# Another order of VectorE's work in the passes of a projection interleaved with neighbourhood attention

## What was changed

In each pass of VectorE's loop over the tiles of odd_in, the split of the next tile goes first, ahead of the maxima; the modulation goes ahead of the normalisation; and the mask of a head pair is no longer added in passes 0 to 4 but in the pass of its first unit, just ahead of that unit's maximum (passes 3, 5, 7, 9, 10, 12, 13 and 14, as `UNITS_AT` has it).

```diff
-        MASK_AT = {0: (0, 1), 1: (2, 3), 2: (4, 5), 3: (6,), 4: (7,)}
...
             for t in range(s.tiles):
                 now = UNITS_AT.get(t, ())
+                split(s.n0 + t + 1)
+                for u in now:
+                    if u == 0:
+                        dve.wait_ge(ld_nab, 12 * 16)
+                    if u % 2 == 0:
+                        masked(u // 2)
                 if now:
                     dve.wait_ge(na.scored, now[-1] + 1)
                 for u in now:
                     maxes(na, u)
-                split(s.n0 + t + 1)
-                if t == 0:
-                    dve.wait_ge(ld_nab, 12 * 16)
-                for g in MASK_AT.get(t, ()):
-                    masked(g)
+                modulation_of(s, t, t % PER, t // PER, najunk)
                 for u in now:
                     normalise(na, u)
-                modulation_of(s, t, t % PER, t // PER, najunk)
                 if t in GATE_DONE:
                     gated(GATE_DONE[t])
```

## What the kernel has to compute

```python
def odd_mixer(h, w_in, w_out, rpb):
    B, S, _ = h.shape
    proj = h @ w_in                              # 1024 -> 4096
    q, k, v, g = jnp.split(proj, 4, axis=-1)
    shp = (B, S, NA_HEADS, NA_HEAD_DIM)          # 16 heads of 64
    out = neighborhood_attention(q.reshape(shp), k.reshape(shp), v.reshape(shp), rpb)
    return (out * jax.nn.silu(g)) @ w_out

# inside neighborhood_attention, for a row of the grid:
        logits = jnp.einsum('bhqd,bhikd->bhqik', q_row, k_blk,
                            preferred_element_type=jnp.float32) * scale + bias
        logits = jnp.where(col_mask[:, None, :], logits, -jnp.inf)
        p = jax.nn.softmax(logits.reshape(B, H, GRID_W, win_r * GRID_W), axis=-1)
        p = p.reshape(B, H, GRID_W, win_r, GRID_W)
        return jnp.einsum('bhqik,bhikd->bhqd', p.astype(v_blk.dtype), v_blk)
```

## Baseline

| what | value |
| --- | --- |
| time, median of 3 runs (lowest to highest) | 2093.14 us (2091.74 to 2093.39) |
| the profiled execution's own time | 2093.39 us |
| its span in the profile | 2091.6 us |
| TensorE busy | 1908.9 us (91%) |
| VectorE busy | 1402.9 us (67%) |
| ScalarE busy | 683.9 us (33%) |
| chain that ended last, by engine | PE 74%, DVE 18%, ACT 3% |

### Profiler output for the unedited kernel

How to read it: one execution, slowest core, us unless ns; L and a number is a source line. 1 busy time by engine, 2 the same in 40 slices (tenths; PEclk the granted TensorE clock), 3 DMA queues, 4 the chain that set the end, 5 groups by cost and what they waited for, 6 DMA issues and landing times.

```text
span 2091.6 us, 26725 instructions
## 1 busy us (share of the span) xinstructions
PE 1908.9 (91%) x10092; PEld 1624.7 (78%) x10092; DVE 1402.9 (67%) x2091; ACT 683.9 (33%) x910; POOL 126.5 (6%) x78
## 2 busy tenths in 40 slices
PE   2973799789999998998999999989999998889998
PEld 2952788778888887886788888878888887678998
DVE  7868799986666676668766666676666225856554
ACT  2443356432222213332322222232222223444432
POOL 2001300200000010002000001100000010010000
PEclk9975799889999999999999999999999999999999
DMA  9840955423443443334333344434333323223444
GB/s 377 313 168 3 238 206 188 181 93 149 150 150 125 167 175 124 134 148 151 121 143 133 146 149 159 164 121 151 141 134 118 105 94 122 91 81 141 162 163 158
DMA packets 75737, 315.77 MB, mean 151 GB/s; under 512 B 19060, under 2 KB 22904, under 8 KB 56344
## 3 DMA queue, kind: packets, MB, share of 16 engines
q1 hardware_dynamic: 75136, 314.15, 41.9%
q10 hardware_dynamic: 536, 0.79, 0.1%
HBM read 313.86 MB, written 1.06 MB: 151 GB/s over the span
## 4 chain that ended last, share of the span: by engine, by line
PE 74%; DVE 18%; ACT 3%; issue 2%; DMA 1%; POOL 1%; SPq 0%; DVEq 0%; ACTq 0%
PE acc L1294 72%; DVE Wl L810 4%; ACT Wh L526 2%; DVE tmp L797 2%; PE psN L1294 1%; DVE psGT L842 1%; DVE psGT L839 1%; DVE psGT L845 1%; DVE najunk L845 1%; DVE najunk L842 1%; DVE XT L797 1%; DMA afirst<-in_ada_w 1%; DVE small L967 1%; PE psN L1356 1%; DVE tmp L985 1%
## 5 line engine op out<-in xcount | busy, mean ns | idle before, releaser
L1294 PE MATMUL acc<-Hh,Wh 128*128 128x512 f32 (+1 forms) x2320 | 809.0, 349 | 57.1 <-DVE Hl L797 23.4
L1294 PE MATMUL acc<-Hl,Wh 128*128 128x512 f32 (+1 forms) x2320 | 801.1, 345 | 0.0
L1294 PE MATMUL acc<-Hh,Wl 128*128 128x512 f32 (+1 forms) x2320 | 800.4, 345 | 0.0
L810 DVE TENSOR_TENSOR Wl<-raw,Wh 128x2048 fp32r<-128x2048 f32 (+1 forms) x214 | 449.6, 2101 | 273.0 <-ACT Wh L526 273.0
L1294 PEld LDWEIGHTS acc<-Hh,Wh 128*128 128x128 f32 x2320 | 448.5, 193 | 119.3 <-issue 62.2
L526 ACT ACTIVATE Wh<-raw 128x2048 fp32r<-128x2048 f32 (+1 forms) x214 | 374.3, 1749 | 352.0 <-PE acc L1294 336.7
L1294 PEld LDWEIGHTS acc<-Hl,Wh 128*128 128x128 f32 x2320 | 448.7, 193 | 50.6 <-issue 0.7
L1294 PEld LDWEIGHTS acc<-Hh,Wl 128*128 128x128 f32 x2320 | 448.1, 193 | 50.7
L1294 PE MATMUL acc<-hidh,Wh 128*128 128x512 f32 (+1 forms) x704 | 259.0, 368 | 0.9 <-DVE Wl L810 0.9
L1294 PE MATMUL acc<-hidl,Wh 128*128 128x512 f32 (+1 forms) x704 | 258.6, 367 | 0.0
L1294 PE MATMUL acc<-hidh,Wl 128*128 128x512 f32 (+1 forms) x704 | 258.6, 367 | 0.0
(11 more groups left out here) (222 smaller groups left out, 1193.8 us busy)
## 6 DMA issues: line engine op xcount, KB each, us to landing
raw<-in_ffn_up SPq DMA_DIRECT2D x88, 1024.0 KB, 4.7
graw<-in_mod_w SPq DMA_DIRECT2D x144, 512.0 KB, 5.4
raw<-in_ffn_down SPq DMA_DIRECT2D x64, 704.0 KB, 4.0
graw<-in_ada_w SPq DMA_DIRECT2D x32, 512.0 KB, 6.2
raw<-in_odd_in SPq DMA_DIRECT2D x16, 1024.0 KB, 4.9
raw<-in_even_in SPq DMA_DIRECT2D x12, 1024.0 KB, 6.8
raw<-in_conv_in SPq DMA_DIRECT2D x12, 1024.0 KB, 4.7
afirst<-in_ada_w SPq DMA_DIRECT2D x8, 1024.0 KB, 13.1
```

The costliest lines, as they stand in the source:

```text
L810: nc.vector.tensor_tensor(Wl[:, half, 0:f], raw[:, slot, 0:f], Wh[:, half, 0:f].bitcast(f32), ALU.subtract)\
L1294: return nc.tensor.matmul(out, lhsT, rhs, start=start, stop=stop)
```

## Timing with the edit

Change in run time: +0.85%.

| what | before | after |
| --- | --- | --- |
| time, median of 4 runs (lowest to highest) | 2092.75 us (2091.74 to 2093.39) | 2110.31 us (2109.81 to 2110.95) |
| ratio | | 1.0085, 95% interval 1.0067 to 1.0102 |
| span of the profiled execution | 2091.6 us | 2106.6 us |
| VectorE busy in the span | 1402.9 us | 1403.9 us |

The changed kernel is 17.6 us slower, 0.85%. VectorE does the same work as before, in a longer stage. The next two rows are the windows view of odd_in, first of before, then of after: the stretch in us, its length, then the busy time of PE, PEld, DVE, ACT and POOL (instructions in brackets), the granted TensorE clock, the DMA share and GB/s.

What follows compares the result with a forecast made beforehand. The prediction took VectorE, not TensorE, to bound stage odd_in. It added 3.7 us for the masks and 8 us for idle time at pass heads to 2093.1 us, giving 2105 us, range 2098 to 2110 us.

Steps and rivals of the forecast that it cites:

- the main mechanism: Heads of passes in odd_in: the split, now first, makes VectorE wait for ScalarE's copy Wh, about 8 us in all.
- the sum: Whole kernel: 2093.1 us before, plus 3.7 us for the masks and 8 us for the splits, giving 2105 us.
- VectorE bounds the stage: Stage odd_in: it lasts as long as VectorE's work there, and the change only moves that work, removing none.
- VectorE idles about 0.7 us at the head of a pass, 8 us over some eleven passes: Next pass's head: ScalarE needs 4.12 us from negated maximum to Wh's end; VectorE has about 3.4 us of work.
- Passes with a take or a gate: Heads of passes: a take or gate hides the 0.7 us idle; value transposes or a gate's tanh on ScalarE add more.
- The masks cost 3.7 us net: Stage start: tile 4's split going first wins 2.1 us, later masks put 5.8 us into the full stretch.
- TensorE gets Wl earlier and gives nothing back: TensorE in odd_in: earlier Wl brings no gain, since its scores and turns hang on the same VectorE passes.
- Everything behind the stage shifts as a whole: After odd_in: all later work moves together by the stage's loss, with no further term in the total.

## Review

### Why the prediction was wrong in size

The forecast was slower by 12 us, 2105 us, at most 2110; it took 2110.31 us, 17.6 us more than before. The direction and the main mechanism were right; the sum was too small, because the same mechanism also costs time in the stage's tail, for which the sum held nothing.

**The main cause** is the place of the split. At the head of the pass VectorE wants ScalarE's copy Wh (the high part of the next weight tile) before ScalarE has made it, because ScalarE makes it behind exponentials that wait for VectorE's maximum, which now itself stands behind a split. With the split alone put back behind the maxima the kernel took 2095.45 us: 14.9 of the 17.6 us are gone, and with them every wait of VectorE of over 0.2 us from pass 3 to the end of the tail.

Point by point:

- *VectorE bounds the stage.* Right: it was busy for 128.7 us before and 129.3 us after, in a stretch 15 us longer.
- *VectorE idles about 0.7 us at the head of a pass, 8 us over some eleven passes.* The mechanism is right, and that the total is so close, 8.92 us, is in part luck: eight passes begin with a wait and not eleven, and they wait 1.1 us on average. Two show 0.62 us, near the 0.7 us worked out; the others have 0.39 to 2.33 us. In pass 5 ScalarE's 4.12 us from the negated maximum to the end of Wh were the same before and after. Putting ScalarE's copies ahead of its exponentials, with VectorE's order unchanged, cut that to 3.58 us, left 3.0 us of the waits and brought the time to 2098.92 us.
- *Passes with a take or a gate (a result or a gate that VectorE finishes in the pass) hide the wait; passes with value transposes or a gate's tanh on ScalarE have more.* Partly: behind passes 4, 8 and 14 there is no wait, and the one behind pass 13, which has transposes and a tanh, is the longest with 2.33 us. But behind pass 6, which has a take, there are 1.45 us, because the drain (ScalarE's copy of a finished tile) waited 1.84 us for the end of TensorE's tile, and behind pass 12, which has neither, there is no wait, as its two units give VectorE more to do: 4.17 us from its last negated maximum to the next split, where Wh needs 4.12 us.
- *The masks cost 3.7 us net.* At the start of the stage right: VectorE waits 3.93 us at passes 1 to 3 where 0.53 us were idle, 3.40 us more. But the prediction added this as if it were independent of the rest. With the masks alone put back the kernel took 2102.32 us, 8.0 us less, and 2.1 us of the waits at the heads of passes 4 to 14 went too. With the split behind the maxima, late masks and the moved modulation together cost only 2095.45 - 2092.39 = 3.1 us against the kernel before, run beside it.
- *TensorE gets Wl earlier and gives nothing back.* Right: its waits for Wl, 3.9 us in the stage before, are gone, and the stage is longer all the same. In their place TensorE waits longer ahead of its products of probabilities and values, 16.4 us in all instead of 5.0 us.
- *Everything behind the stage shifts as a whole.* This is the step that failed: nothing stood in the sum for the stage's tail, which cost 2.12 us more of VectorE's idle time. TensorE's second but last product of probabilities and values waits there for ScalarE's copies, these stand behind the last unit's exponentials, and those wait for a maximum that now stands behind a split: its negation starts 3.70 us into the last pass (389.15 less 385.45), where it was 1.50 us before. First TensorE's row of before, then TensorE and ScalarE in after:

```profile
376.87 1.88 PE L1294 MATMUL psN<-naP,natok 128*64 128x256 f32 x8 [2.50 <-ACT naP L625]
```
```profile
391.04 1.98 PE L1294 MATMUL psN<-naP,natok 128*64 128x256 f32 x8 [4.89 <-ACT naP L624]
...
395.52 0.60 PE L1400 MATMUL psT<-ident,tmp 128*128 128x128 f32 x4
```
```profile
396.16 0.66 ACT L624 ACTIVATE naP<-psT 128x256 f32<-128x256 f32 x2 [2.70 <-PE psT L1400]
398.62 0.39 ACT L693 ACTIVATE od_proj<-psN 128x256 f32<-128x256 f32 x1 [1.80 <-PE psN L1294]
```

  TensorE waited 4.89 us for those copies (2.50 us before), transposed the last unit at 395.52, and the last result came to VectorE at 399.04, after a wait of 1.53 us; before, VectorE found it ready. With ScalarE's copies ahead of its exponentials this wait is gone, and with the split alone put back as well; no run altered the tail alone.

The terms that were left out: 2.1 us of tail, 1.4 us that the waits and the new order cost beyond VectorE's shown idle time, and 0.7 us behind the stage (counted from the stage's norm, which begins at 242.18 us before and 240.66 us after, the kernel's end comes 15.0 + 1.5 = 16.5 us later, 15.8 of them in the stage). The waits came 0.9 us above and the masks' term 0.3 us below the forecast. The last 1.1 us between 16.5 and the medians' 17.6 us are in no trace: the profiled execution took 2108.35 us, less than any of the four that give the median. What lies behind the 0.7 us was not tried. The range ended 0.3 us below the measured time; drawn in the same way around a sum with the tail's 2.1 us, it would have reached it.

The Trainium skill, page "Trainium Architecture — The Big Picture", section "Inside one NeuronCore", says that each engine has its own instruction stream and that engines meet only through semaphores. The trace agrees: Wh was late by 0.62 us in pass 6 while ScalarE had stood idle for 5.01 us just before, because in its own order drain and Wh stood behind exponentials whose maximum was missing.

### What to carry to other kernels

When work is moved ahead on an engine that is full, follow what it needs back through the other engine's program order: a result that was made in time for its old place may stand there behind something that waits for the very engine one wants to feed. Measure the time from the event that releases the other engine to the needed result (here 4.12 us), and set it against the work left between the two on the full engine (here about 3.5 us); the difference is paid in every pass that has no other work to fill it. Work that fills idle time at a stage's start (the masks) costs nothing only there, and the last pass of a pipeline has waits of its own, which belong in the sum.

### What the hardware showed beside this

TensorE's granted clock fell in the tail, in both kernels. The windows view of after (columns: the stretch in us, its length, busy time of PE, PEld, DVE, ACT and POOL with instructions in brackets, the granted clock, the DMA share and GB/s) shows it, of a stretch with next to no work on TensorE, of the twelve products behind it, and of the work after those:

```profile
386.00:391.00 5.00, 0.14 (x2) 0.00 (x0) 4.89 (x8) 1.65 (x7) 0.00 (x0) 0.75 0.40 141
393.00:395.20 2.20, 2.20 (x12) 2.20 (x11) 2.06 (x6) 0.39 (x1) 0.00 (x0) 0.50 0.12 48
396.00:398.00 2.00, 2.00 (x20) 1.74 (x20) 1.40 (x4) 0.66 (x2) 0.00 (x0) 1.00 0.00 0
```

Behind the idle time of 4.89 us the clock was at 0.50, that is 1.2 of 2.4 GHz, and one product of 256 columns is shown with 0.41 us, later with 0.28 us at 1.00. In the kernel before, behind 2.50 us of idle time, the clock was 0.50 as well (from 378.7 to 380.2). So it is part of the tail's length in both. The eight products right behind the idle time took 1.98 us after and 1.88 us before, so it explains little of the difference there.

Inside the stage the clock fell in the changed kernel too, to 0.50 from 293.1 to 296.3 us and from 330.5 to 333.8 us, where it stayed at 1.00 in the kernel before. The second time the drain did not have to wait; the first time it did. These are TensorE's eight products of probabilities and values in pass 5, first before, then after:

```profile
293.36 1.09 PE L1294 MATMUL psN<-naP,natok 128*64 128x256 f32 x8 [1.90 <-issue]
```
```profile
293.11 1.98 PE L1294 MATMUL psN<-naP,natok 128*64 128x256 f32 x8 [3.53 <-issue]
```

The profile names no releaser for this idle time; ScalarE's copies, which the products read, end at 292.38 + 0.63 = 293.01 in after. Behind 3.53 us of idle time, at the lower clock, the products with the four scores behind them took 1.4 us longer than before. They belong to the tile for whose end the drain waited 1.84 us, which led to VectorE's wait of 1.45 us at the head of pass 7. With the masks alone put back TensorE stood idle for 2.69 us at this place, its clock stayed at 1.00, the products took 1.09 us, and VectorE's wait was gone. No run changed the clock alone, so the clock's share in that wait is argued from these rows and not shown.
